# Gathering the u rows two slots ahead of the v rows in a product-key expert layer, with rings of 7 and 6 buffers for 5 and 8

**Trace summary.** One profiled execution on the slowest core, in us unless ns is written; L12 is line 12 of the kernel. 1 busy time (PEld: TensorE's weight loads), 2 busy tenths in 40 slices (PEclk: granted clock), 3 DMA queues, 4 the chain that ended last, 5 costly groups with the idle time before them and its releaser, 6 DMA issues.

```text
span 4479.4 us, 37668 instructions
## 1 busy us (share of the span) xinstructions
PE 3442.7 (77%) x11336; PEld 1787.9 (40%) x11336; DVE 2540.6 (57%) x5796; ACT 1088.1 (24%) x2819; POOL 2484.5 (55%) x2237
## 2 busy tenths in 40 slices
PE   6797877547888588896887688887787778679665
PEld 1343754344555233432554234434343234235222
DVE  0123744267766767555686576654856645755653
ACT  1122333211111135212232254431211121121111
POOL 0000300026666667666777576675677777777775
PEclk9898978779898889998999899998899899889988
DMA  9322311247888899999999998999899999999997
GB/s 353 135 101 90 109 66 49 97 153 264 293 289 285 326 348 398 381 377 357 379 360 358 384 354 309 358 334 391 315 373 358 351 389 365 344 376 363 352 341 273
DMA packets 400795, 1332.22 MB, mean 297 GB/s; under 512 B 53572, under 2 KB 57748, under 8 KB 398551
## 3 DMA queue, kind: packets, MB, share of 16 engines
q0 software_dynamic: 309808, 1127.00, 67.9%
q1 hardware_dynamic: 87720, 181.21, 11.1%
q10 hardware_dynamic: 3072, 21.66, 1.2%
HBM read 1287.71 MB, written 46.35 MB: 298 GB/s over the span
## 4 chain that ended last, share of the span: by engine, by line
PE 26%; POOL 17%; issue 12%; DVE 12%; DMA 10%; ACT 2%; another core or an unknown queue 1%; SPq 0%; DVEq 0%; ACTq 0%; POOLq 0%
PE PS L1982 15%; POOL vbuf L1870 9%; POOL ubuf L1867 8%; DMA ubuf<-in_peer_u,idx 6%; PE PS L1646 5%; DVE ubuf L2025 4%; PE PS L2282 2%; DMA sh<-pre_scratch 1%; PE PS L1376 1%; ACT diag L1941 1%; PE PS L1312 1%; DVE scr L1786 1%; DVE scr L1790 1%; DMA ckeys<-rest_scratch 1%
## 5 line engine op out<-in xcount | busy, mean ns | idle before, releaser
L1982 PE MATMUL PS<-vbuf,diag 128*128 128x512 f32 x3920 | 2014.3, 656 | 624.3 <-ACT diag L1941 426.9
L2025 DVE SCALAR_TENSOR_TENSOR ubuf<-ubuf,h2e 128x1024 f32<-128x1024 f32 x1056 | 1288.0, 1223 | 952.2 <-DMA ubuf<-in_peer_u,idx 796.7
L1870 POOL DMA_INDIRECT vbuf<-in_peer_v,idx x1024 | 1191.2, 1163 | 658.3 <-PE PS L1982 342.9
L1982 PEld LDWEIGHTS PS<-vbuf,diag 128*128 128x128 f32 x3920 | 773.4, 209 | 1630.0 <-issue 1059.5
L1867 POOL DMA_INDIRECT ubuf<-in_peer_u,idx x1024 | 1130.7, 1104 | 434.6 <-issue 303.6
L1947 ACT ACTIVATE acts<-dots 128x2 f32<-128x2 f32 x528 | 107.1, 203 | 2215.8 <-DVE ubuf L2025 1578.2
L1941 ACT ACTIVATE diag<-ident,coef 128x128 f32<-128x128 f32 x980 | 336.0, 386 | 6.5 <-remote 2.8
L1646 PEld LDWEIGHTS PS<-h2T,wq 128*128 128x128 f32 x2304 | 287.5, 194 | 82.3 <-issue 76.0
L1646 PE MATMUL PS<-h2T,wq 128*128 128x128 f32 x2304 | 289.7, 277 | 5.1 <-ACT h2T L1595 4.8
L405 PE MATMUL PS<-w_in_sb,hT 128*128 128x512 f32 (+1 forms) x640 | 252.5, 553 | 4.0 <-DVE hT L426 2.8
L2282 PE MATMUL PS<-wst,hT 128*128 128x512 f32 x448 | 210.4, 602 | 0.0
(11 more groups left out here) (404 smaller groups left out, 3263.1 us busy)
## 6 DMA issues: line engine op xcount, KB each, us to landing
wada<-in_w_ada SPq DMA_DIRECT2D x12, 2048.0 KB, 18.6
wq<-in_peer_wq SPq DMA_DIRECT2D x8, 2048.0 KB, 31.4
ubuf<-in_peer_u,idx POOLq DMA_INDIRECT x1024
vbuf<-in_peer_v,idx POOLq DMA_INDIRECT x1024
w_in_sb<-in_w_in ACTq DMA_DIRECT2D x8, 1796.0 KB, 10.1
wst<-in_w_in SPq DMA_DIRECT2D x7, 2048.0 KB
sh<-pre_scratch SPq DMA_DIRECT2D x15, 768.0 KB, 5.6
sh<-pre_scratch SPq DMA_DIRECT2D x36, 256.0 KB
```

Source lines behind the costliest of these rows:

```text
L1870: pool.indirect_dma_start(out=g["vbuf"][:, c % RV_, :], out_offset=None, in_=d["peer_v"][0], in_offset=bass.IndirectOffsetOnAxis(ap=at, ax ...
L1982: last = pe.matmul(PS[:, h, :], g["diag"][:, (at - 1) % DIAGS, :], g["vbuf"][:, c % RV_, h * 512:(h + 1) * 512], start=(n == 0), stop=(n = ...
L2025: dve.scalar_tensor_tensor(g["ubuf"][:, c % RU, :], g["ubuf"][:, c % RU, :], 1.0, g["h2e"][:, t % 2, :], ALU.mult, ALU.mult, accum_out=g[" ...
```

**Old kernel.**

| | us |
|---|---|
| median of 3 runs (4480.43 to 4489.32) | 4482.95 |
| the profiled execution | 4481.07 |
| span of its trace | 4479.4 |

**Reference program.**

```python
def peer(x, lp):            # x: tokens x 1024; u_tab, v_tab: 16384 x 1024, float32
    ...
        top_s, pos = lax.top_k(cand_s, PEER_TOPK)
        eidx = jnp.take_along_axis(cand_i, pos, axis=-1)
        gate = jax.nn.softmax(top_s, axis=-1)
        u = jnp.take(u_tab, eidx, axis=0)
        act = jax.nn.gelu(jnp.einsum('thkd,td->thk', u, xb).astype(F32), approximate=False)
        coef = (gate * act).astype(xb.dtype)
        vv = jnp.take(v_tab, eidx, axis=0)
        return jnp.einsum('thk,thkd->td', coef, vv)
```

**Modification.** GpSimd's step c used to issue u(c) and then v(c). It now issues u(c) and then v(c-2); two steps are added at the end for the last two v gathers. The rings have 7 buffers for u and 6 for v, where they had 5 and 8, so that the memory taken is the same. Nothing else is changed, and no work is added or removed.

```diff
-RU, RV_ = 5, 8
+RU, RV_ = 7, 6
+EARLY = 2
...
-        def gather(c):
+        ALL = number(NT, SLOTS[NT])
+
+        def row_numbers(c):
             t, n = (NT, c - number(NT, 0)) if c >= number(NT, 0) else divmod(c, NSLOT)
+            return t, n, g["idx_s"][:, n:n + 1] if group(t) else idx[:, t % HELD, n:n + 1]
+
+        def gather_u(c):
+            t, n, at = row_numbers(c)
             if n == 0 and group(t):
                 pool.wait_ge(f["packed"], 16 * 8)
             elif n == 0:
                 pool.wait_ge(r["idx_ready"], t + 1)
-            at = g["idx_s"][:, n:n + 1] if group(t) else idx[:, t % HELD, n:n + 1]
             some(pool, f["dotted"], c - RU + 1)
             pool.indirect_dma_start(out=g["ubuf"][:, c % RU, :], out_offset=None, in_=d["peer_u"][0],
                                     in_offset=bass.IndirectOffsetOnAxis(ap=at, axis=0)).then_inc(self.u_in[c % RU], 16)
+
+        def gather_v(c):
+            _, _, at = row_numbers(c)
             self.v_free(pool, c - RV_)
             pool.indirect_dma_start(out=g["vbuf"][:, c % RV_, :], out_offset=None, in_=d["peer_v"][0],
                                     in_offset=bass.IndirectOffsetOnAxis(ap=at, axis=0)).then_inc(self.v_in[c % RV_], 16)
+
+        def gather(c):
+
+            if c < ALL:
+                gather_u(c)
+            if c >= EARLY:
+                gather_v(c - EARLY)
...
-        slots = Between(gather, number(NT, SLOTS[NT]))
+        slots = Between(gather, ALL + EARLY)
         weave(slots, tiles(), finish())
         slots.rest()
```

**After the run.** Change in run time: +0.31%.

| | before | changed |
|---|---|---|
| median us | 4484.16 (26 runs, 4470.59 to 4498.61) | 4497.84 (26 runs, 4486.59 to 4516.99) |
| span of the trace, us | 4479.4 | 4493.4 |

The changed kernel takes 1.0031 times as long, 95% interval 1.0022 to 1.0040: about 14 us slower.

The account below looks back on a forecast made before the run. It took the DMA engines, busy 0.99 of the steady stretch at 378 GB/s, as the bound, so only idle DMA time can be won. Terms: 4483 - 10 + 20 + 5 = 4498 us; it predicted 4495 us, between 4445 and 4560 us.

Parts of the forecast that it names:

- gain of 10 us: GpSimd's u gathers: of their 64.9 us wait for dots only about 10 us is won; the rest becomes the v wait.
- charge of 5 us: Eight tile ends: VectorE waits for the last v, 1 or 2 us each in effect, say 5 us.
- charge of 20 us: VectorE's own 76 sums: of 190 us of stall, gathers already issued cover most; 20 us is charged.
- The size of the stall: VectorE's 76 sums: three more gathers, about 4.2 us, against a 1.22 us dot; some 2.5 us each, 190 us in sum.
- The other side: u ring's 64.9 us is real idle DMA time, stalls hidden: near 4440 us; faster by over 0.2% given 0.30.

**Why the prediction of a small loss was right, and which terms were off.**

**The forecast.** It was 4495 us; its terms, a gain of 10 us and charges of 20 and 5 us on 4483 us, add up to 4498 us, and 4497.84 us was measured. The direction and the cause of the loss came out as argued. That the number is so near is partly luck: the gain of 10 us and the charge of 5 us each came to nothing that can be measured and the charge of 20 us to about 14 us, so the errors cancel.

**The main cause.** The change makes the kernel about 14 us slower (4484.16 to 4497.84 us, ratio 1.0031, 1.0022 to 1.0040) because VectorE, in program order, waits for the v rows of the slots that it sums itself. It wants v(c) right behind the dot of slot c+1, and the change issues v(c) only behind u(c+2). The idle time before those sums rose from 2.6 to 181.7 us, and the dots behind them came later. TensorE's diagonals, and so the release of the v buffers, depend on those dots; GpSimd's waits for both rings together rose from 407.8 to 419.6 us. Two results show that the sums are the cause. With no slot summed on VectorE the kernel took 4497.05 us without the change and 4496.92 us with it, and GpSimd waited 478.2 us for the two rings in both. With the sums kept but put one pair of slots later, the changed kernel took 4478.72 us and its sums waited 0.0 us, while the same edit left the kernel before where it was (4485.54 us). With u only one slot ahead the sums waited 16.8 us, as one gather has to land there behind the u rows of the last dot in place of three; that kernel took 4485.97 us against 4478.77 us of the kernel before on the same chip (ratio 1.0016, 1.0000 to 1.0032), which doesn't settle whether its loss went with the wait.

**What the sums are worth.** Putting 76 slots on VectorE saves the kernel before about 13 us (4497.05 without them, 4484.07 us with them, on one chip). The changed kernel takes 4497.84 us with them and 4496.92 us without: the stall eats all of the gain, as far as can be measured.

**The size of the stall.** The prediction took three gathers of 1.4 us less a dot of 1.22 us and called it some 2.5 us a sum, 190 us in all. The trace shows 181.7 us, and the cause held, but the working did not: 4.2 less 1.22 is 3.0 us, which for 76 sums makes 227 us. Of the 72 sums in the group 57 waited 179.1 us for no named releaser or for the v rows (158.6 us in 48 and 20.5 us in 9), 3.1 us each, and the others hardly at all. A stall sized too small and a count taken too large gave nearly the right total.

**What of it reaches the end.** The prediction charged 20 of the 190 us, as the DMA engines hold gathers already issued. The stretch from the first of the 72 sums to the last became 21.3 us longer in the traces (1505.9 to 1527.2 us) with the DMA share down from 0.97 to 0.95; putting the sums later gave 19 us back in the medians (4497.84 less 4478.72, the latter of 12 runs spread from 4464.83 to 4508.93), and the pair without sums puts the whole loss of 14 us on them. The charge was an estimate with no row for how much the backlog covers; 14 to 21 us is what it came to, about a tenth of the stall. Of the 179.1 us that VectorE waited longer before sums, it waited 145.3 us less before dots (952.2 to 806.9 us): much of the stall only took the place of waits for u rows. The Trainium skill says of VectorE's queue, on the page "Perfetto Trace Analysis", section "Tensor Engine Instruction (MATMUL, LD_WEIGHTS)", that VectorE, ScalarE and GpSimd are strictly first in, first out. The trace agrees: behind a sum before which VectorE stood idle for 3.92 us, the next two instructions, a dot among them, started with no idle time. The same page of the Trainium skill, in "Summary: the profiler window per engine type", leaves the time in the wait queue out of what the profiler reports as a VectorE instruction. Here too the trace agrees, since a sum lasts 1284 ns in the mean before and 1285 ns after while the idle time ahead of it grew seventyfold.

**The freed u ring.** The prediction held that the 64.9 us in which u gathers waited for dots is shadowed by the v wait behind it, which the use of slot c-8 ends in either kernel, and credited 10 us. The runs bear the shadow out. The wait fell to 0.3 us and the v gathers' wait for TensorE rose by 76.4 us; in the pair without sums 67.7 us went from the one to the other with no change of the time; with five u buffers in place of seven the changed kernel took 1.0038 times the kernel before on its chip (1.0023 to 1.0053; 4495.18 to 4478.77 us), with seven 1.0031. This term was off: not 10 us but nothing that can be measured. The intervals are some 7 us wide to either side, so a gain of a few us stays possible.

**The tile ends.** The prediction charged 5 us for VectorE's wait for the last v rows at eight tile ends, 1 or 2 us each; that would be 8 to 16 us. VectorE's idle time ahead of its work on the tile's output, as far as the trace ties it to TensorE or to nothing, grew from 28.1 to 37.8 us, and in the pair without sums from 27.8 to 33.0 us, while the time of that pair differs by 0.1 us. So a wait of that size is there, but no effect of it on the time can be measured. No run changes the tile ends alone.

**The other side.** The strongest case against was 4440 us, if the u ring's wait were real idle DMA time and the stalls were hidden. Both conditions failed: the wait went over to the v ring without a gain, and the stalls cost the 14 us.

**What to carry to other kernels.**

When two streams of loads are staggered, look for every reader of the later stream and its place in its engine's program: TensorE read these rows two or three dots later and lost nothing that could be measured (4497.05 and 4496.92 us with no slot summed on VectorE), VectorE read a few of them right behind the next dot and that cost the kernel 14 us. Where a ring's wait is followed on the same issuing engine by a wait that is released later by the same chain, more buffers for the first ring may only rename the wait, as they did here; compare both waits, before and after, as one sum. If such a stagger is wanted, move the early reader by as many slots as the loads: that edit alone brought the changed kernel from 4497.84 to 4478.72 us. That is not shown to be faster than the kernel before (ratio 0.9992, 0.9973 to 1.0010): no run here shows a gain from the stagger.

**What the runs showed of the hardware that was not expected.**

Most of VectorE's stalls did not reach the end of the kernel, even with the DMA engines at a busy share of 0.95 to 0.97: 179 us of added idle time in front of 72 instructions cost 14 us in the medians, while the rate of the stretch fell from 362 to 356 GB/s. Nothing else was unexpected.
